# Seven products for eight in the gate and up projections, all tile pairs of chunk one first, and a K-outer down projection

### What does this kernel compute?

```python
D_MODEL, SEQ, DEPTH, DEC_BATCH, D_FF, CONV_W = 1024, 1024, 2, 8, 2816, 3

def conv_ffn(x, prev, w_up, conv_w, conv_b, w_down):
    T = x.shape[1]
    gu = x @ w_up                                   # (T, 1024) @ (1024, 5632)
    g, u = gu[..., :D_FF], gu[..., D_FF:]
    gfull = jnp.concatenate([prev.astype(g.dtype), g], axis=1)
    gc = conv_b + sum(conv_w[j] * gfull[:, j:j + T] for j in range(CONV_W))
    return (jax.nn.silu(gc) * u) @ w_down, gfull[:, T:]

# per layer i, for the prompt and the sample rows
xp = layer_norm(ALPHA * xp + hp, ln_g[i, 0], ln_b[i, 0])      # hp: mixer output
fp, sp = conv_ffn(xp, zeros_prev, w_up[i], conv_w[i], conv_b[i], w_down[i])
xp = layer_norm(ALPHA * xp + fp, ln_g[i, 1], ln_b[i, 1])
```

### What does the change do?

Chunks become 352, 340 and 340 columns. Only chunk one still multiplies gate and up rows as before; its 22 tile pairs all come first. Then chunks two and three together are done as 22 units: with the K dimension halved, gate and up as the two block rows and the two chunks as the two block columns, a unit is a 2 x 2 block product, made by a Strassen scheme of seven products (4 K tiles, 12 matmuls, 340 columns each) where eight stood. GpSimd makes four sums of weight blocks of 128 x 512 for each unit, ScalarE and VectorE split seven operands of 128 x 512, and VectorE combines the seven results with seven additions of 340 columns. Four sums of activations (128 x 1360 each) are made once. An operand has one buffer: in the units its next use is split three products ahead, in chunk one's pairs the halves of a block are split once the block's predecessor has been used. The hidden rows go out to DRAM (`h_scr`) and come back in the down stage, where ScalarE and VectorE split them. The down stage goes through K first: four output tiles in four PSUM banks, two K tiles of them for each block of weights; the last four tiles of chunk three go tile by tile as before. The steps of the norms of chunks two and three stand at `int(0.8 * at)` from blocks 24 and 34. The diff, cut to the core of it:

```diff
+PARTS = ((0, 352), (352, 340), (692, 340))
+NQ = PARTS[1][1]
+WQ = 2 * NQ
+HB = KT // 2 * P
+KP = FT // 2
+DOWN_PIECES = (8, 8, 6)
...
+FIRST_UNITS = FT
...
+PRODUCTS = ((A11, B11), (S2, T2), (S3, T3), (S1, T1), (A12, B21), (A22, T4), (S4, B22))
+UNITS = [("c", m) for m in range(FIRST_UNITS)] + [("q", m) for m in range(FIRST_UNITS)]
...
+def trunk_items(layer):
+    items = [("o", c, m, 0) for c in range(NCH) for m in range(KT)]
+    for n, (kind, m) in enumerate(UNITS):
+        if kind != "q":
+            items += [("g", n, m, 0), ("u", n, m, 0)]
+        if kind != "c":
+            items += [("P", n, m, i) for i in range(len(PRODUCTS))]
     for c in range(NCH):
-        slots += [(kind, c, m, j) for m in range(FT) for j, kind in enumerate("gu")]
-        slots += [("d", c, m, j) for m in range(KT) for j in range(len(DOWN_PIECES))]
+        items += [("k", c, 0, kp) for kp in range(KP)]
+        if c < NCH - 1:
+            items += [("k", c, 1, kp) for kp in range(KP)]
+        else:
+            items += [("d", c, m, j) for m in range(KT // 2, KT) for j in range(len(DOWN_PIECES))]
     if layer == 0:
-        slots += [("p", 0, i, 0) for i in range(len(AHEAD))]
-    return slots
+        items += [("p", 0, i, 0) for i in range(len(AHEAD))]
+    return items
...
+def operand_plan():
+    last = {A11: O_ITEMS - 3, A12: O_ITEMS - 3, A21: O_ITEMS - 2, A22: O_ITEMS - 2, S2: O_ITEMS - 1, S1: O_ITEMS - 1,
+            S3: O_ITEMS - 1, S4: O_ITEMS - 1}
+    plan = []
+    for n in range(len(UNITS)):
+        for operand, (first, end) in unit_uses(n).items():
+            free = last[operand] + 1
+            look = 3 if ITEMS[first][0] == "P" else 2
+            plan.append((max(free, first - look), first, n, operand, free))
+            last[operand] = end
+    plan.sort(key=lambda x: (x[0], x[1]))
+    return plan, last
...
+def hidden_free(c, kt):
+    if c > 0:
+        return AT["k", c - 1, 1, kt // 2] + 1
+    n = len(UNITS) - 1
+    product = 1 if kt <= 2 else 2 if kt <= 6 else 3 if kt <= 10 else 5 if kt <= 14 else 6
+    return AT["P", n, UNITS[n][1], product] + 1
+def hidden_at(c, kt):
+    return max(hidden_free(c, kt), DOWN[c] + kt // 2 - 4)
...
 def norm_block(stage, what, at):
-    end = stage_end(stage)
-    if what == "mean":
-        return end + 2 + (10 if stage == 2 else 0)
     if stage == 0:
-        return end + 2 + at + (1 if what == "var" else 0)
-    if what == "affine":
-        at += 0.5
-    return (26, 66)[stage - 1] + int(2 * at) if stage < NCH else end + 2 + int(2 * at)
+        return stage_end(0) + 2 + at + (1 if what == "var" else 0)
+    if stage == 1 and what == "mean":
+        return stage_end(1) + 2
+    if stage < NCH:
+        return (O_ITEMS, O_ITEMS + 10)[stage - 1] + int(0.8 * at)
+    return stage_end(stage) + 3 + at
...
+            def store_pair(r):
+                sp.wait_ge(s_pmul, r + 1)
+                off, m = PARTS[1][0], UNITS[PAIRED[r]][1]
+                sp.dma_start(dram["h_scr"][m][:, off:off + WQ], h_pair[r % 2]).then_inc(q_out[r % 2], 16)
...
+            def split_operand(n, operand, free):
+                act.wait_ge(s_blk, free)
+                if operand in sum_at:
+                    act.wait_ge(s_sum, len(SUM_OPS) * TURN[n] + SUM_OPS.index(operand) + 1)
+                    src = sum_at[operand]
+                else:
+                    j = 1 if operand in (A21, A22) else 0
+                    act.wait_ge(w_in[(2 * n + j) % 4], arrived[n, j])
+                    src = raw_of(n, operand)
+                act.copy(operand_hi(operand), src).then_inc(s_whi, 1)
...
+            def first_tap(r, m):
+                k, g, a = WQ - NS, g_pair[r % 2], h_pair[r % 2]
+                act.wait_ge(s_hist, r + 1)
+                act.wait_ge(s_c11, r + 1)
+                act.wait_ge(s_c12, r + 1)
+                need(act, q_out[r % 2], 16 * (r // 2))
+                act.activation(a[:, 0:k], g[:, 0:k], ACT.Identity, scale=taps[:, m, 0:1], bias=taps[:, m, 3:4]).then_inc(s_ptap, 1)
...
+            def turned_high(i):
+                act.wait_ge(s_tadd, TURN_ORDER.index(i) + 1)
+                act.copy(turned(0, i).rearrange("p (k c) -> p k c", k=KT // 2), turn_at[i]).then_inc(s_thi, 1)
+            def hidden_high(c, kt):
+                i, n = FT * c + kt, PARTS[c][1]
+                act.wait_ge(s_blk, hidden_free(c, kt))
+                act.wait_ge(h_in[i % 4], 16 * (i // 4 + 1))
+                act.copy(hidden(0, kt, n), small[:, i % 4, 0:n]).then_inc(s_hhi, 1)
...
+            def sum_blocks(n):
+                r = TURN[n]
+                def add(operand, in0, in1, op):
+                    k = len(SUM_OPS) * r + SUM_OPS.index(operand)
+                    if r > 0:
+                        pool.wait_ge(s_wlo, lows((PAIRED[r - 1], operand)))
+                    if operand in (S2, S4):
+                        pool.wait_ge(s_sum, k - (1 if operand == S2 else 2))
+                        pool.wait_ge(s_sum, k)
+                    pool.tensor_tensor(sum_at[operand], in0, in1, op).then_inc(s_sum, 1)
+                for j in range(2):
+                    pool.wait_ge(w_in[(2 * n + j) % 4], arrived[n, j])
+                if r == 0:
+                    pool.wait_ge(s_blk, O_ITEMS)
+                a11, a12, a21, a22 = (raw_of(n, x) for x in (A11, A12, A21, A22))
+                add(S1, a21, a22, ALU.add)
+                add(S2, sum_at[S1], a11, ALU.subtract)
+                add(S3, a11, a21, ALU.subtract)
+                add(S4, a12, sum_at[S2], ALU.subtract)
+            def turned_low(i):
+                pool.wait_ge(s_thi, HIGH_ORDER.index(i) + 1)
+                pool.wait_ge(s_blk, O_ITEMS)
+                hi, lo = (turned(x, i).rearrange("p (k c) -> p k c", k=KT // 2) for x in range(2))
+                pool.tensor_tensor(lo, turn_at[i], f32(hi), ALU.subtract).then_inc(s_tlo_pool, 1)
...
+            def turn_x():
+                z1, z2 = z[1], z[0]
+                k = KT // 2
+                dve.wait_ge(s_ln, 4 * NCH)
+                dve.tensor_tensor(turn_at[T1], z2[:, 0:k, 0:NQ], z1[:, 0:k, 0:NQ], ALU.subtract).then_inc(s_tadd, 1)
+                dve.wait_ge(s_tadd, 1)
+                dve.tensor_tensor(turn_at[T3], z2[:, k:KT, 0:NQ], z2[:, 0:k, 0:NQ], ALU.subtract).then_inc(s_tadd, 1)
+                dve.wait_ge(s_tadd, 2)
+                dve.tensor_tensor(turn_at[T2], z2[:, k:KT, 0:NQ], turn_at[T1], ALU.subtract).then_inc(s_tadd, 1)
+                dve.wait_ge(s_tadd, 3)
+                dve.tensor_tensor(turn_at[T4], z1[:, k:KT, 0:NQ], turn_at[T2], ALU.subtract).then_inc(s_tadd, 1)
...
+            def hidden_low(c, kt):
+                i, n = FT * c + kt, PARTS[c][1]
+                dve.wait_ge(s_hhi, i + 1)
+                dve.tensor_tensor(hidden(1, kt, n), small[:, i % 4, 0:n], f32(hidden(0, kt, n)), ALU.subtract).then_inc(s_hlo, 1)
...
+            def pair_parts(b, n, i):
+                r = TURN[n]
+                bank = pair_bank(r, i)[:, 0:NQ]
+                g, u = g_pair[r % 2], u_pair[r % 2]
+                dve.wait_ge(s_blk, b)
+                if i == 1:
+                    dve.wait_ge(s_p1, r + 1)
+                    dve.tensor_tensor(u_both, p_one, bank, ALU.add).then_inc(s_u2, 1)
+                if i == 2:
+                    dve.wait_ge(s_u2, r + 1)
+                    dve.tensor_tensor(u_part, u_both, bank, ALU.add).then_inc(s_t, 1)
+                if i == 3:
+                    dve.tensor_tensor(p_three, u_both, bank, ALU.add).then_inc(s_w, 1)
+                    dve.wait_ge(s_t, r + 1)
+                    need(dve, s_pmul, r - 1)
+                    dve.tensor_tensor(u[:, NQ:WQ], u_part, bank, ALU.add).then_inc(s_c22, 1)
+                if i == 4:
+                    need(dve, s_psave, r - 1)
+                    need(dve, s_pconv, r - 1)
+                    dve.tensor_tensor(g[:, 2:2 + NQ], p_one, bank, ALU.add).then_inc(s_c11, 1)
+                if i == 5:
+                    dve.tensor_tensor(u[:, 0:NQ], u_part, bank, ALU.add).then_inc(s_c21, 1)
+                if i == 6:
+                    dve.wait_ge(s_w, r + 1)
+                    dve.tensor_tensor(g[:, 2 + NQ:2 + WQ], p_three, bank, ALU.add).then_inc(s_c12, 1)
+            def pair_convolve(r, m):
+                k, g, a = WQ - NS, g_pair[r % 2], h_pair[r % 2]
+                dve.wait_ge(s_hist, r + 1)
+                dve.wait_ge(s_ptap, r + 1)
+                dve.scalar_tensor_tensor(out=a[:, k:WQ], in0=g[:, 2 + k:2 + WQ], scalar=tap(m, 2), in1=state[:, m, 0, :],
+                                         op0=ALU.mult, op1=ALU.add)
+                dve.scalar_tensor_tensor(out=a[:, 0:k], in0=g[:, 1:1 + k], scalar=tap(m, 1), in1=a[:, 0:k], op0=ALU.mult,
+                                         op1=ALU.add).then_inc(s_pcv, 1)
+                dve.wait_ge(s_pcv, r + 1)
+                dve.scalar_tensor_tensor(out=a[:, 0:k], in0=g[:, 2:2 + k], scalar=tap(m, 2), in1=a[:, 0:k], op0=ALU.mult,
```

(126 more changed lines are left out.)

675 lines of the change are left out of this document (427 added, 248 removed).

### What did one profiled run look like?

The page is one execution under the profiler, slowest core; times in us unless marked ns, Lnnn a source line. Parts: engine busy times, 40 slices in busy tenths (PEclk is TensorE's granted clock), DMA queues, the critical chain, the costliest instruction groups (busy, mean ns, idle before and its releaser), DMA issues. The chain is left out here.

```text
span 3094.2 us, 55049 instructions
## 1 busy us (share of the span) xinstructions
PE 3035.8 (98%) x21115; PEld 2923.0 (94%) x21115; DVE 1764.0 (57%) x3604; ACT 1500.2 (48%) x3199; POOL 1050.3 (34%) x1077
## 2 busy tenths in 40 slices
PE   8999999999999989999999999999899999999998
PEld 7999999999999969999999999989799999999997
DVE  3234343343434467776675486479777766655765
ACT  4554554555455544444453354357755444533543
POOL 4344343434444414331232132154243313221322
PEclk9999999999999989999999999999999999999999
DMA  6776777677677364444444444411244444444443
GB/s 239 275 253 228 267 265 241 237 269 274 215 265 268 134 227 166 132 141 135 136 136 141 136 137 151 140 51 53 84 146 136 137 134 139 155 137 137 164 150 106
DMA packets 131460, 536.51 MB, mean 173 GB/s; under 512 B 24016, under 2 KB 45920, under 8 KB 128368
## 3 DMA queue, kind: packets, MB, share of 16 engines
q1 hardware_dynamic: 130688, 532.21, 50.3%
q10 hardware_dynamic: 288, 0.52, 0.0%
q0 software_dynamic: 224, 0.26, 0.0%
HBM read 494.70 MB, written 215.41 MB: 230 GB/s over the span
## 5 line engine op out<-in xcount | busy, mean ns | idle before, releaser
L1455 ACT CAST w_hi<-raw 128x1024 fp32r<-128x1024 f32 (+1 forms) x456 | 468.4, 1027 | 869.4 <-PE bank L104 829.8
L102 PE MATMUL bank<-x_hi,w_hi 128*128 128x352 f32 (+1 forms) x2208 | 711.4, 322 | 3.5 <-DVE w_lo L1676 2.1
L103 PE MATMUL bank<-x_lo,w_hi 128*128 128x352 f32 (+1 forms) x2208 | 705.8, 320 | 0.0
L104 PE MATMUL bank<-x_hi,w_lo 128*128 128x352 f32 (+1 forms) x2208 | 702.5, 318 | 0.0
L1676 DVE TENSOR_TENSOR w_lo<-raw,w_hi 128x1024 fp32r<-128x1024 f32 (+1 forms) x456 | 558.9, 1228 | 216.5 <-ACT w_hi L1455 215.5
L102 PE MATMUL a_gemm<-x_hi,a_w_hi 128*128 128x352 f32 (+1 forms) x1728 | 560.6, 324 | 11.3 <-DVE x_lo L718 11.3
L103 PE MATMUL a_gemm<-x_lo,a_w_hi 128*128 128x352 f32 (+1 forms) x1728 | 553.4, 320 | 0.0
L104 PE MATMUL a_gemm<-x_hi,a_w_lo 128*128 128x352 f32 (+1 forms) x1728 | 551.2, 319 | 0.0
L102 PEld LDWEIGHTS bank<-x_hi,w_hi 128*128 128x128 f32 x2208 | 414.8, 188 | 6.2 <-DVE w_lo L1676 2.9
L103 PEld LDWEIGHTS bank<-x_lo,w_hi 128*128 128x128 f32 x2208 | 415.3, 188 | 1.4
L104 PEld LDWEIGHTS bank<-x_hi,w_lo 128*128 128x128 f32 x2208 | 415.0, 188 | 0.0
(11 more groups left out here) (303 smaller groups left out, 5552.7 us busy)
## 6 DMA issues: line engine op xcount, KB each, us to landing
raw<-w_up SPq DMA_DIRECT2D x264, 512.0 KB, 3.5
roll<-cache SPq DMA_DIRECT2D x128, 1023.5 KB
raw<-w_down SPq DMA_DIRECT2D x96, 512.0 KB, 3.4
raw<-w_a SPq DMA_DIRECT2D x72, 512.0 KB, 3.7
roll<-cache SPq DMA_DIRECT2D x16, 2044.0 KB
raw<-w_o SPq DMA_DIRECT2D x48, 512.0 KB, 3.6
raw<-w_down SPq DMA_DIRECT2D x48, 384.0 KB, 3.0
vT<-a_vt SPq DMA_DIRECT2D x24, 516.0 KB, 6.2
```

The source lines that it names most:

```text
L102: pe.matmul(out, w_hi, x_hi, start=first, stop=False)
L103: pe.matmul(out, w_hi, x_lo, start=False, stop=False)
L104: return pe.matmul(out, w_lo, x_hi, start=False, stop=last)
L1455: act.copy(w_hi[:, b % RING, cols], raw[:, b % RING, cols]).then_inc(s_whi, 1)
```

### What were the times without the change?

| what | value |
|---|---|
| median of 3 runs | 3092.35 us (3090.02 to 3092.74) |
| span of the profiled execution | 3094.2 us |
| TensorE (PE) busy | 3035.8 us, 98% |
| VectorE (DVE) busy | 1764.0 us, 57% |
| ScalarE (ACT) busy | 1500.2 us, 48% |
| GpSimd (POOL) busy | 1050.3 us, 34% |
| mean granted TensorE clock | 0.992 |

### Did it help?

Slower: a run takes 4.4% more time than it did.

| what | before | after |
|---|---|---|
| median | 3092.51 us (4 runs, 3090.02 to 3092.74) | 3229.82 us (4 runs, 3227.94 to 3233.2) |
| ratio after / before | | 1.0445, 95% interval 1.043 to 1.0459 |
| span of the profiled execution | 3094.2 us | 3226.2 us |
| TensorE busy | 3035.8 us | 3004.4 us |
| VectorE busy | 1764.0 us | 2001.2 us |

The account below looks back on a forecast made before the run. TensorE was taken to bound the kernel where the change acts: 3092 - 82 + 2 x (18 + 8 + 3) = 3068 us, taken as 3064 since some waits overlap, with 3028 to 3096 us in 8 of 10 cases.

Parts of the forecast that it names:

- The saving: Gate and up of chunks two and three: 264 fewer matmuls per layer at 0.155 us, 41 us, 82 us in both.
- three terms of what is given back: TensorE's waits per layer: 18 us in chunk one's pairs, 8 us in the down stage, 3 us in the units.
- The loss in the units: Units: VectorE's 11.2 us fit beside 13.0 us of matmuls, with small waits where a unit begins, 3 us per layer.
- Chunk one's pairs: Chunk one: two norms in 20 blocks make 49 + 40 us of VectorE work in 77 us; TensorE waits 18 us per layer.
- The down stage: Down stage: hidden splits and bursts of residuals added to VectorE cost 8 us per layer, its start included.
- The rival: Units: VectorE's in-order waits on ScalarE and GpSimd stretch each from 13 to 16 us, about 3196 us; slower had 0.11.

Follow-up runs that it names:

- the kernel with all other repairs: The repaired kernel of 3109.1 us, with everything from the variance on in the norms of chunks two and three two blocks later still: 3096.9 us, ratio 1.0004.
- repaired kernel of 3109.1 us: Changed kernel with spread norms, three weight slots, tap behind casts, later down-stage variance, two gate and up banks each, VectorE making all activation low parts: 3109.1 us, ratio 1.005.

### Why was the prediction wrong?

The main cause of the measured 137.3 us: in all three stretches that the change rebuilt, TensorE now waits for VectorE, 161.8 us in both layers together. In the units VectorE's operations are lengthened beside GpSimd's new sums and leave too little room; in chunk one's pairs and at the start of the down stage the results come late because of where their steps, buffers and loads stand. Per layer, 41 us of matmuls were saved, and 57 us were lost in chunk one's tile pairs (224.7 us against some 168 at full rate), 37 us in the 22 units (14.71 us against 13.04 each) and about 15 us in the down stage: 2 x (57 + 37 + 15 - 41) = 136 us. The 15 us are what is left over when each layer is measured from its first to its last sums matmul, where the first layer became 72 us longer and the second 63: some 19 and 12 us. TensorE's waits in the down stage for low parts and the fold are 15.6 and 11.2 us.

The forecast was 3092 us less 82 saved, plus 2 x (18 + 8 + 3) us given back in chunk one, the down stage and the units. The saving held; all three terms of what is given back were too small, by 39, 7 and 34 us per layer, which is 160 us in both. A time of a single run below is uncertain by some 5 us.

- **The saving was sized right.** The forecast took 264 matmuls of 155 ns per layer, 41 us, and 13.0 us for a unit. With GpSimd's weight sums cut to 8 of 512 columns (work left out) a unit took 13.06 us and TensorE was busy 100% of the window in the units. In that kernel the saving is there.
- **The loss in the units was taken as 3 us per layer; it was 37.** This is the first step that failed: the forecast let 11.2 us of VectorE's work fit into a unit of 13.0 us. That sum came from rows of a stretch without GpSimd's four new sums, and no price was set on them; with the sums cut to 8 columns VectorE's work was 10.2 us per unit. Beside them an 8-column tap took 1.27 us in place of 0.22, a 672-column tap 1.84 in place of 0.92, a raw block's low part 0.93 in place of 0.69: some 2.9 us of lengthened operations per unit. VectorE was busy 87.6% of 14.71 us, 12.9 us, and idled 1.7 us behind a cast that ScalarE made after a tap which itself waited for VectorE. Putting the tap behind the casts took 0.98 us off a unit (35 us in all), cutting the sums to 8 columns 1.65 us (70 us in all), leaving out a quarter of the units' matmuls only 0.11 us (7 us in all). No other engine waited for one of GpSimd's sums in ten units of the trace, so it is the lengthening that costs and not late sums.
- **Chunk one's pairs were priced at 18 us per layer; they cost 57.** This is the larger miss. The forecast named the right things (two norms in 20 blocks, one block of look-ahead, fold and variance on one block) but summed VectorE's work against the time (89 us in 77) and did not follow who waits for whom. In the trace TensorE waits 38.7 us in this stretch: 22.1 for the gate multiplication that frees the single up bank, 8.5 for folds, 8.1 for low parts. VectorE is not full there: it is busy 147.5 of the 224.7 us. From 1248 to 1380 us it idles 27.5 us behind casts of ScalarE, and ScalarE idles 24.5 us behind norm rows of VectorE: they take turns waiting for each other. The remaining 18 us fit the lower granted clock, 0.92 over the stretch: TensorE is busy 186 us there for 168 us of work. In the kernel with spread norms it was busy 180 us at a clock of 0.95, with the tap, slots and banks repaired and the variance four blocks behind 171 us at 0.99; no run changed the clock alone. The single bank had no term at all. Spreading the norms and the sums of activations took the pairs to 203.5 us, with three slots to 198.0, and with two banks and the variance four blocks behind as well to 181.4; three slots alone gave 4 us.
- **The down stage was priced at 8 us per layer and was about 15.** Its longest wait is at its start, 5.6 us in the first layer and 6.1 in the second, where weight loads stand in the queue behind loads of hidden rows that wait for buffers. Loading the weights first in the changed kernel gained nothing (3231.0 us), where one of these loads then held the queue itself. In the kernel with all other repairs, together with an earlier save on GpSimd, it gained 12 us. The two edits were not run apart, but the first layer's down stage got 8.3 us shorter, and the pairs, where the save acts, kept their length.
- **The rival had the right sign, and half of the mechanism.** The forecast's strongest way to the other side was in-order waits on ScalarE and GpSimd stretching a unit from 13 to 16 us, 3196 us. A unit went to 14.7, partly by such a wait (the tap ahead of the cast) and more by lengthened operations, which the rival did not name; chunk one brought the rest of the loss. Its 3196 us are nearer to the measured time than the forecast, but by partly other means. A chance of 0.11 for a slower kernel was far too small: 11.2 us of work in a 13.0 us unit left 1.8 us, and the lengthening alone took 2.9.

With the waits repaired and the arithmetic unchanged the kernel takes 3084.7 us, 0.9975 of the kernel before: of 82 us saved, 8 arrive. The sums beside VectorE hold another 30 to 35 us: with 8-column sums a repaired kernel of 3109.1 us fell to 3073.8, and its unit from 13.76 to 13.11 us.

### What carries over to other kernels?

Work taken off a busy TensorE is a gain only if the engine that feeds it has room in time, not in share: add up that engine's operations for one unit at the durations they have beside the new neighbours. Here VectorE at 87.6% of a unit held TensorE back, and at 78.0% it did not; where between the two the limit lies was not measured. A low share is no proof either: in chunk one VectorE was busy 66% of the time, and its results came late all the same, since it works in program order and waited itself. When work is moved to GpSimd, price what it does to VectorE's operations with two SBUF inputs. After a reordering look at single buffers and banks, at pairs of steps that fell on one block, and at loads that wait at the head of a queue; each was small or missing here in the forecast, and together they were more than half of the loss.

### What did the runs show of the hardware?

VectorE and GpSimd lengthened each other. VectorE's operations with two SBUF inputs grew: a tap of 8 columns took 1.27 us beside GpSimd's sums of 512 columns and 0.22 us beside sums of 8, and two low parts of 1360 columns took 8.82 us beside two of GpSimd's, where VectorE alone made four at 1.80 us each. VectorE's additions with one PSUM input stayed at 0.50 us in the same units. GpSimd's sums of 512 columns took 1.26 us at the shortest and some 1.85 us at the median. The page "SBUF — State Buffer" of the Trainium skill says in its section "SBUF: two separate sides" that a VectorE operation with two SBUF inputs and a GpSimd operation that reads SBUF take a shared pair of ports in turn, each for its whole length. The trace agrees with that rule, down to the 8-column tap that ended 0.03 us after GpSimd's sum.

TensorE's granted clock fell where it waited for others. In the kernel with a quarter of the units' matmuls left out it was 0.90 over a 100 us window in which TensorE was busy 77% of the time, with waits of up to 3.4 us. In the changed kernel it was 0.75 over 20 us of chunk one in which TensorE was busy 57%, and 1.00 in the window of the units at 89.8% busy, with waits of up to 1.7 us. Within chunk one's pairs TensorE's busy time above the 168 us of work was 18 us at a clock of 0.92 in the changed kernel, 12 us at 0.95 with the norms spread, and 3 us at 0.99 with the waits repaired. So a wait in chunk one cost more than its own length, as far as rows can tell without a run that changes the clock alone.
